# Two weight units in one transfer: rows of 16 KB instead of 8 KB in the second half of a streamed encoder layer

### What is the reference?

```python
def reference(x, norm_mix_g, w_in, a_sinks, b_rel_bias, w_branch_a, w_branch_b, w_gate,
              w_out, norm_mlp_g, w_mlp_in, w_mlp_out, norm_final_g):
    ...
    for l in range(DEPTH):
        xn = rms_norm(h, norm_mix_g[l])
        proj = xn @ w_in[l]                       # q, k, v of two attention mixers
        ...
        y_a = att_a @ w_branch_a[l]
        y_b = att_b @ w_branch_b[l]
        gates = jax.nn.sigmoid(xn @ w_gate[l])
        merged = gates[..., :D_MODEL] * y_a + gates[..., D_MODEL:] * y_b
        h = h + merged @ w_out[l]
        hn = rms_norm(h, norm_mlp_g[l])
        u = jnp.square(jax.nn.relu(hn @ w_mlp_in[l]))
        h = h + u @ w_mlp_out[l]
    return rms_norm(h, norm_final_g)
```

### What does the change do?

From unit 104 on, up to the last two units, a transfer takes two units where the plan gives it two adjacent slots: 2 MB, in rows of 16 KB at a pitch of 20 KB, from an array of their own (`pairs`). Slots are planned in fixed twos (0 and 1, 2 and 3, ...; the odd slot of each ring stays alone and takes one unit), and a pair is issued when the later of its two slots is free. Both its units are waited for on one semaphore, that of the first slot. The cut diff leaves out how the two arrays are laid out on the host.

```diff
-def slots():
+PAIRS_FROM, PAIRS_TO = 104, UNITS - 2
+
+
+def transfers():
 
     done = [STREAM.index(("vb", GROUPS - 1, u)) for u in range(4)]
-    free = [(-1, s) for s in range(RING)] + [(done[s % 4], RING + s) for s in range(LATE_SLOTS)]
-    taken = []
-    for unit in range(UNITS):
-        taken.append(min(free))
-        free.remove(taken[-1])
-        free.append((2 * unit + 1, taken[-1][1]))
-    return [s for _, s in taken], [piece for piece, _ in taken]
-
-
-SLOT_OF, FREE_BEHIND = slots()
+    free = {s: -1 for s in range(RING)} | {RING + s: done[s % 4] for s in range(LATE_SLOTS)}
+    alone = [(s,) for s in free]
+    together = [tuple(range(s, min(s + 2, first + count))) for first, count in ((0, RING), (RING, LATE_SLOTS))
+                for s in range(first, first + count, 2)]
+    made, unit = [], 0
+    while unit < UNITS:
+        places = together if PAIRS_FROM <= unit < PAIRS_TO - 1 else alone
+        behind, places = min((max(free[s] for s in p), p) for p in places)
+        made.append((unit, places, behind))
+        for s in places:
+            free[s] = 2 * unit + 1
+            unit += 1
+    return made
+
+
+TRANSFERS = transfers()
+SLOT_OF = [s for _, places, _ in TRANSFERS for s in places]
+FREE_BEHIND = [behind for _, places, behind in TRANSFERS for _ in places]
+
+
+LANDED_AT = [places[0] for _, places, _ in TRANSFERS for _ in places]
+LANDED_USE = [sum(before <= unit and p[0] == LANDED_AT[unit] for before, p, _ in TRANSFERS) for unit in range(UNITS)]
 HALVED = MIXED + (UNITS - 1,)
-SLOT_USE = [SLOT_OF[:unit + 1].count(SLOT_OF[unit]) for unit in range(UNITS)]
+
+
+def pieces_of(length):
+
+    if length == 2:
+        return [STREAM[2 * unit:2 * unit + 4] for unit, places, _ in TRANSFERS if len(places) == 2]
+    return [[STREAM[1], STREAM[3]]] + [STREAM[2 * unit:2 * unit + 2] for unit, places, _ in TRANSFERS
+                                       if len(places) == 1 and STREAM[2 * unit][0] != "x" and unit not in MIXED]
+
+
+WEIGHT_UNITS, PAIRED_UNITS = pieces_of(1), pieces_of(2)
 
 
 
...
@@ -289,6 +313,11 @@
         def raw_unit(unit):
             s = SLOT_OF[unit]
             return ring[:, s, :] if s < RING else late_ring[:, s - RING, :]
+
+        def raw_pair(unit):
+            s = SLOT_OF[unit]
+            both = ring[:, s:s + 2, :] if s < RING else late_ring[:, s - RING:s - RING + 2, :]
+            return both.rearrange("p a n -> p (a n)")
 
         def raw_piece(j):
             return raw_unit(j // 2)[:, j % 2 * PIECE:(j % 2 + 1) * PIECE]
@@ -415,9 +444,8 @@
 
         @block.sync
         def _(sp):
-            weight = 0
-            for unit in range(UNITS):
-                free = FREE_BEHIND[unit]
+            weight = pair = 0
+            for unit, places, free in TRANSFERS:
                 for j in range(max(free - 1, 0), free + 1):
                     if STREAM[j][0] == "x":
 
@@ -434,6 +462,10 @@
                     sp.dma_start(raw_piece(2 * unit), context[0][:, half]).then_inc(half_landed[HALVED.index(unit)], 16)
                     sp.dma_start(raw_piece(2 * unit + 1), weights[0][:, half]).then_inc(unit_landed[SLOT_OF[unit]], 16)
                     weight = 1
+                    continue
+                if len(places) == 2:
+                    sp.dma_start(raw_pair(unit), pairs[pair][:, 0:2 * UNIT]).then_inc(unit_landed[places[0]], 16)
+                    pair += 1
                     continue
                 if kind == "x":
                     src = context[u // 2]
@@ -473,7 +505,7 @@
                 if j // 2 in HALVED and j % 2 == 0:
                     act.wait_ge(half_landed[HALVED.index(j // 2)], 16)
                 else:
-                    act.wait_ge(unit_landed[SLOT_OF[j // 2]], 16 * SLOT_USE[j // 2])
+                    act.wait_ge(unit_landed[LANDED_AT[j // 2]], 16 * LANDED_USE[j // 2])
                 if USED[j] > HI_SLOTS:
 
                     act.wait_ge(piece_used, USED[j] - HI_SLOTS)
```

More of the change, by code:

```diff
@@ L51 @@
 UNIT = 2048
-ROW_PITCH = UNIT + 1024
+PITCH_PAD = 1024
 PIECE = UNIT // 2
@@ L95 @@
 MIXED = (0, 1)
-WEIGHT_UNITS = [STREAM[1]] + [t for unit, t in enumerate(STREAM[::2]) if t[0] != "x" and unit not in MIXED]
 USED = np.cumsum([t[0] != "x" for t in STREAM]).tolist()
@@ L216, in panels_at, with build @@
     return [k for k, at in enumerate(table) if at == j]
-def build(nc, context, own, weights, consts_in, att_bias, out):
+def build(nc, context, own, weights, pairs, consts_in, att_bias, out):
     with ExitStack() as ctx:
@@ L1218, in rows_of @@
     part = w[row0 * P:(row0 + count) * P, columns]
-    return part.reshape(count, P, -1).transpose(1, 0, 2).reshape(P, UNIT)
+    return part.reshape(count, P, -1).transpose(1, 0, 2).reshape(P, PIECE)
 def paired_heads():
@@ L1235, in stream_of, with laid_out @@
                "up": (inputs["w_mlp_in"][0], N4), "down": (inputs["w_mlp_out"][0], N4)}
[L1236 to L1241, removed]
+    def laid_out(units):
+        made = np.zeros((len(units), P, len(units[0]) * PIECE + PITCH_PAD), np.float32)
+        for i, unit in enumerate(units):
+            for h, (kind, n, u) in enumerate(unit):
+                w, columns = sources[kind]
+                blocks = PIECE // columns
+                made[i, :, h * PIECE:(h + 1) * PIECE] = rows_of(w, u * blocks, blocks, slice(n * columns, (n + 1) * columns))
+        return made
+    return {"weights": laid_out(WEIGHT_UNITS), "pairs": laid_out(PAIRED_UNITS)}
 def attention_bias(table, core):
@@ L1265 @@
     nc = bass.Bass("TRN2", target_bir_lowering=False, dynamic_dma_scratch_size=256)
-    shared = {"weights": stream_of(inputs)}
+    shared = stream_of(inputs)
     gains = [inputs[n].reshape(KB, P).T for n in ("norm_mix_g", "norm_mlp_g", "norm_final_g")]
@@ L1280 @@
     args = [nc.dram_tensor(name, in_maps[0][name].shape, F32, kind="ExternalInput").ap()
-            for name in ("context", "own", "weights", "consts", "att_bias")]
+            for name in ("context", "own", "weights", "pairs", "consts", "att_bias")]
     out = nc.dram_tensor("out", (CHUNK, D), F32, kind="ExternalOutput").ap()
```

### What does the profiler show before the change?

The page is one execution under the profiler, slowest core; times in us unless marked ns, Lnnn a source line. Parts: engine busy times, 40 slices in busy tenths (PEclk is TensorE's granted clock), DMA queues, the critical chain, the costliest instruction groups (busy, mean ns, idle before and its releaser), DMA issues.

```text
span 806.5 us, 11450 instructions; the slowest of 8 cores (798.7 to 806.5 us)
## 1 busy us (share of the span) xinstructions
PE 709.8 (88%) x3434; PEld 554.3 (69%) x3434; DVE 650.2 (81%) x715; ACT 553.2 (69%) x689; POOL 15.0 (2%) x26
## 2 busy tenths in 40 slices
PE   5899999999999999896988998899888777686985
PEld 3789988998899897685765766666655444453664
DVE  3987578788876867789898999999979787786875
ACT  4966386576655666576776888888876666666763
POOL 2400000000000000000000000000000000000000
PEclk7999999999999999998998899999999999989998
DMA  8999978689878799999999999999999999999981
GB/s 233 337 340 296 278 247 292 215 274 330 282 236 260 258 313 336 338 330 343 328 339 338 338 340 339 334 336 338 339 340 332 342 338 343 330 342 341 339 304 32
DMA packets 36235, 247.80 MB, mean 307 GB/s; under 512 B 4304, under 2 KB 4432, under 8 KB 6864
## 3 DMA queue, kind: packets, MB, share of 16 engines
q1 hardware_dynamic: 34224, 244.20, 90.8%
q10 hardware_dynamic: 1952, 2.88, 1.2%
HBM read 246.54 MB, written 0.52 MB: 306 GB/s over the span
## 4 chain that ended last, share of the span: by engine, by line
PE 47%; DMA 16%; SPq 16%; DVE 7%; issue 7%; ACT 7%; ACTq 0%; DVEq 0%
SPq L446 15%; PE bank L1016 11%; PE bank L1018 10%; DMA ring<-weights 8%; PE bank L1031 8%; PE bank L1032 8%; PE bank L1033 8%; ACT w_hi L497 5%; DMA late_ring<-weights 4%; DVE ring_lo L723 3%; DMA ring<-context 2%; DVE late_lo L723 2%; PE bank L1130 2%; DMA bias<-att_bias 1%; ACT staged L535 0%
## 5 line engine op out<-in xcount | busy, mean ns | idle before, releaser
L723 DVE TENSOR_TENSOR ring_lo<-ring,w_hi 128x1024 fp32r<-128x1024 f32 x321 | 380.1, 1221 | 91.0 <-ACT w_hi L497 90.1
L497 ACT ACTIVATE w_hi<-ring 128x1024 fp32r<-128x1024 f32 x321 | 322.3, 1050 | 93.8 <-PE bank L1033 49.6
L723 DVE TENSOR_TENSOR late_lo<-late_ring,w_hi 128x1024 fp32r<-128x1024 f32 x134 | 159.1, 1219 | 21.4 <-ACT w_hi L497 21.3
L497 ACT ACTIVATE w_hi<-late_ring 128x1024 fp32r<-128x1024 f32 x134 | 134.7, 1048 | 30.4 <-DMA late_ring<-weights 24.0
L1016 PE MATMUL bank<-w_hi,att 128*128 128x512 f32 x320 | 134.9, 422 | 22.3 <-DVE ring_lo L723 9.8
L1016 PE MATMUL bank<-w_hi,x_st 128*128 128x512 f32 x256 | 104.3, 408 | 12.2 <-DVE ring_lo L723 12.1
L1016 PEld LDWEIGHTS bank<-w_hi,att 128*128 128x128 f32 x320 | 61.2, 191 | 61.1 <-issue 50.2
L1018 PE MATMUL bank<-ring_lo,x_st 128*128 128x512 f32 x256 | 101.0, 395 | 0.0
L1031 PE MATMUL bank<-w_hi,xn 128*128 128x256 f32 (+1 forms) x272 | 79.8, 294 | 2.0 <-DVE ring_lo L723 2.0
L1032 PE MATMUL bank<-ring_lo,xn 128*128 128x256 f32 (+1 forms) x272 | 79.4, 292 | 0.0
L1033 PE MATMUL bank<-w_hi,xn 128*128 128x256 f32 (+1 forms) x272 | 79.4, 292 | 0.0
(11 more groups left out here) (206 smaller groups left out, 876.6 us busy)
## 6 DMA issues: line engine op xcount, KB each, us to landing
ring<-weights SPq DMA_DIRECT2D x159, 1024.0 KB, 14.9
late_ring<-weights SPq DMA_DIRECT2D x67, 1024.0 KB, 32.2
ring<-context SPq DMA_DIRECT2D x3, 1024.0 KB, 15.7
bias<-att_bias ACTq DMA_DIRECT2D x10, 256.0 KB, 9.1
ring<-weights SPq DMA_DIRECT2D x4, 512.0 KB, 19.6
ring<-context SPq DMA_DIRECT2D x2, 512.0 KB, 9.4
late_rest<-own SPq DMA_DIRECT2D x1, 512.0 KB, 7.3
out<-row_out SPq DMA_DIRECT2D x3, 128.0 KB, 2.9
```

The costliest lines, as they stand in the source:

```text
L497: nc.scalar.activation(hi_piece(j), src, ACT.Copy).then_inc(piece_hi, 1)
L723: nc.vector.tensor_tensor(lo_piece(j), raw, hi_piece(j).bitcast(F32), ALU.subtract)\
```

### How fast was the old version?

| | us |
|---|---|
| time, median of 3 runs | 801.53 (799.79 to 802.7) |
| the profiled execution, its own time | 808.07 |
| its span, slowest core (0) / fastest core (7) | 806.5 / 798.7 |
| TensorE matmul busy | 709.8 (88%) |
| VectorE busy | 650.2 (81%) |
| ScalarE busy | 553.2 (69%) |
| moved by DMA | 247.80 MB, mean 307 GB/s |

### What did the forecast say?

The prediction took the landing of the last weight byte, plus a tail, to set the end. A 2% better rate (-7 us) and a longer tail (+3 us) summed to -4 us: 797.5 us, between 786 and 805.

### What happened to the run time?

The kernel now needs 1.2% more time.

The changed kernel takes 811.61 us (median of five runs, four of them 810.28 to 812.45) against 802.17 us before (median of five, four of them 799.79 to 802.7): ratio 1.012, 95% interval 1.0103 to 1.0138. It is slower by 9.4 us. The forecast was 797.5 us. In some runs the cores of a die show a lower granted clock and the kernel takes longer (818.27 us before, 854.56 us after); the ratios leave such runs out.

A forecast was written before the change was run, and what follows sets the result against it.

The forecast's parts named there:

- coarser slots wouldn't starve the queue: Paired units' issue: late transfers wait 32.2 us from issue to landing, ten units' worth, so no loss was expected.
- The rate, forecast 2% higher: Weight stream of the paired units: fewer, longer packets and fewer completions raise the rate by a guessed 2%, -7 us.
- The tail, forecast 3 us longer: End of the kernel: a pair is usable only when all of it has landed, some 3 us more tail.
- The rival named in the prediction: Weight stream: HBM limits the rate at any row length, only the longer tail remains, 804.5 us; no separate chance given.

The follow-up runs named there:

- run 9: Not a follow-up run: in "the transfers run 9 units ahead up to unit 77" run is a verb, and 9 counts units ahead by the plan.

### Why was the prediction wrong?

**The main cause: the queue ran dry where the plan changes.** From 385 to 395 us the DMA engines of the slowest core moved 2 GB/s instead of 343, and 12.7 us of transfer were lost (8 to 13 us on the eight cores) in a stage that the transfers bound, so nothing gave them back. Issuing single units of 1 MB in rows of 8 KB, each with a semaphore of its own, at the moments of the new plan alone made the kernel 13.9 us slower (815.31 us, ratio 1.0177) with the same hole. Rows, size and completion of the transfers have no part in the hole.

**How the plan makes the hole.** Pairs sit on fixed twos of slots. At unit 104 the slots come free in the order 3, 4, 9, 13, 11, 15, 5, ..., the order in which single units had been put there. Slots 3, 4, 9, 13 and 11 each lack their neighbour, so unit 104 goes to slot 15, behind the use of unit 93; before, it went to slot 3 behind unit 88. Eleven units ahead instead of sixteen: SyncE's issue stood still from 372.6 to 394.7 us, and the longest wait before the change was 9.1 us in this stage. What had been issued by then was landed after some 12 us, at about 385 us.

**The step that failed: that coarser slots wouldn't starve the queue, because ten units' worth waits in it.** The ten units came from the median of 32.2 us from issue to landing, a median over the transfers into the late slots, most of which travel after unit 104; on its strength the prediction put a loss by coarser slots at nothing. The same page of the profile has, for the units into the ring,

```profile
ring<-weights SPq DMA_DIRECT2D x159, 1024.0 KB, 14.9
```

By the plan the transfers run 9 units ahead up to unit 77 and 16 only from unit 95 on, so around unit 104 the queue was still short: on the slowest core of the changed kernel the last six units ahead of it took a median of 13.3 us from issue to landing. SyncE's wait was 22.1 us. Once all units travel by the new plan they are issued 15 or 16 ahead, much as before; the prediction did not look at the passage into it, where it is 11. With pairs from unit 136 on and the last ten units alone, the passage cost less: the wait was 15.6 us, the queue lasted nearly that long, and the kernel took as long as before (ratio 0.9997, 0.9976 to 1.0017), with a remnant of 3 us on the slowest core where the plan changes. That pairs can be begun too early as well showed with pairs from unit 64 on: 7 us slower (ratio 1.0087), with fewer bytes fetched by 400 us; 4 of these 7 us have no place in the sum.

**The rate, forecast 2% higher: higher, but by how much is not settled.** From 510 to 750 us the cores moved a median of 343 GB/s after and 338 before, 1.5%, or 5 us over the 110 units instead of 7. Part of that may belong to the one profiled execution before, which was 6 us above the kernel's median and moved 335 GB/s against 340 from 300 to 375 us, ahead of the change. With the new plan and rows of 8 KB the rate was 341 to 342 GB/s, which leaves the long rows 1 to 2 GB/s. On the other side, in the kernel with pairs from unit 136 on and the last ten units alone the rate rose within one execution from 340 GB/s (410 to 480 us, single units) to 344 (510 to 750 us, mostly pairs), where the kernel before went from 339 to 338. The Trainium skill, "HBM Reference", Specifications, gives a core about 358 GB/s when both cores of a pair stream; the trace stays below it, and most of the way from 338 to 358 was not to be had by longer rows.

**The tail, forecast 3 us longer: right in kind, 1 to 2 us in size.** From the stream's end to the kernel's end it went from 16.7 to 18.7 us, or by 1 us with the stream's end set earlier; behind the last pair ScalarE had eight pieces in a row without a wait. With the last ten units alone, in the kernel whose pairs begin at unit 136, it was 16.3 us.

The sum is then +12.7 (hole) - 5 (rate) + 2 (tail) = +9.7 us; +9.4 us were measured. That it fits so closely is in part luck: the hole is the slowest core's, the other two terms are medians of the cores, and the rate is uncertain by some us. The rival named in the prediction, the same rate and only a longer tail at 804.5 us, was not what happened either: the loss came from a term that the sum did not have.

### What carries over to other kernels?

Check a new plan of buffers at the seam where the old plan hands over, not in its steady state: count how many units ahead each transfer is issued there, and compare the wait with the queue's depth at that moment, not with a median over the run. Nothing gave the hole back in this stage, which the transfers bound, so a gain of 1.5% in rate over 340 us is gone after 5 us with an empty queue. And where units travel together, let the last ones travel alone: it took 2 to 3 us off the tail here.

### What did the runs show of the hardware that was not expected?

Twice the row length and transfers of 2 MB (26,304 packets on SyncE's queue instead of 34,224) moved a median of 343 GB/s instead of 338 with all eight cores streaming; the plan alone, with rows of 8 KB, moved 341 to 342. Why the rate rose without longer rows no run here shows; it may belong to the one profiled execution before, whose 335 GB/s from 300 to 375 us, ahead of the change, stand against 340. The Trainium skill, "DMA: Bandwidth & Descriptors", Rules for kernel authors, names 128 partitions and at least 1 MiB a transfer for the best bandwidth; these traces agree in that going from 1 to 2 MB, with rows twice as long, added only 1 to 2 GB/s at the same plan.
